# Attention stage of a decoder step in another order: stick-breaking heads first, in pairs

### What is the reference?

```python
h = rms_norm(x)                                   # (1024 prompt rows, 8 x 8 sample rows) x 1024, all float32
qa,ka,va (12 heads), qb,kb,vb (8 heads), ga, gb = split(h @ w_in)      # head size 64
# mixer A: 3 groups of 4 heads, (window, dilation) = (128,1), (512,4), (2048,16): 129 keys per query
o_a = sum_g softmax_weight_g * softmax(qa.k/8 + rel_bias) @ va
# mixer B: stick-breaking, strictly causal, 8 heads
z = qb.kb/8 + b_h
a = sigmoid(z) * product over later keys of (1 - sigmoid(z))
o_b = a @ vb                                      # sample queries: 2,048 paged keys and 8 new ones
x += w_out(sigmoid(ga) * (o_a @ w_branch_a) + sigmoid(gb) * (o_b @ w_branch_b))
mem_k, mem_v = rms_norm(memory) @ w_ck, rms_norm(memory) @ w_cv        # 256 memory rows, 4 heads
x += cross_attention(rms_norm(x), mem_k, mem_v);  x += squared_relu_mlp(rms_norm(x));  y = rms_norm(x)
```

### What does the change do?

Stick-breaking heads come first, two heads (a pair) at a time. The scores of a pair are issued in turn from the two halves of 64 partitions, into four banks (0 to 3). The turned tiles are written into the banks that the head's scores came from. The value products of the two heads of a pair alternate between the two 64-column halves of the array. The page sweep runs in four chunks, one for each pair, with the key pages and the value pages of a chunk in two cache buffers each; the carried product goes from chunk to chunk. A gate unit is issued in two halves, and its sigmoid is applied as it leaves PSUM. The four window heads follow, with two sets of three banks. The sample group's window scores and values come last, with the memory products among them. The four window biases have a buffer each; the last one (`wb[3]`) shares its place with the sweep's scratch rows. The order on GpSimd follows this. The diff, cut; SBUF places, PSUM banks and semaphores that only move are left out.

```diff
-        jobs = [("w", h) for h in range(HPG)] + [("b", h) for h in range(SBH)]
-        NJ = len(jobs)
-        chunks_of = {"w": [range(0, 4), range(4, 8), range(8, 11)], "b": [range(0, 4), range(4, 8)]}
-        turn_chunks = [(n, x) for n in range(NJ) for x in range(len(chunks_of[jobs[n][0]]))]
...
-        GATE_JOBS = 8
+        PAIRS = SBH // 2
...
@@ -524,18 +528,17 @@
             def window_bias(h):
                 for g in range(3):
                     at = sum(WKEYS[0:g])
-                    gp.dma_start(wb[h % 2][:, at:at + WKEYS[g]], lines(h, SEG[g][0], (SHIFT[g], P), (1, WKEYS[g]))
-                                 ).then_inc(s_wb[h % 2], 16)
+                    gp.dma_start(wb[h][:, at:at + WKEYS[g]], lines(h, SEG[g][0], (SHIFT[g], P), (1, WKEYS[g]))).then_inc(s_wb[h], 16)
...
             def cache_load(n):
                 if n >= 4:
                     gp.wait_ge(s_cu, n - 3)
                 dst = cache[:, n % 4, :]
-                if n < 8:
+                if n >= 16:
                     c = window_columns[n % 4]
-                    gp.dma_start(dst[:, 0:c.stop - c.start], (kwin if n < 4 else vwin)[:, c]).then_inc(s_c[n % 4], 16)
+                    gp.dma_start(dst[:, 0:c.stop - c.start], (kwin if n < 20 else vwin)[:, c]).then_inc(s_c[n % 4], 16)
                 else:
-                    pool, m = (kpool, n - 8) if n < 16 else (vpool, n - 16)
+                    pool, m = (kpool if n % 4 < 2 else vpool), 2 * (n // 4) + n % 2
                     for x in range(2):
                         gp.indirect_dma_start(out=dst[:, x * 512:(x + 1) * 512], out_offset=None, in_=pool,
                                               in_offset=bass.IndirectOffsetOnAxis(ap=idx[:, 2 * m + x:2 * m + x + 1], axis=0)
...
-
+            gp.wait_ge(s_idx, 1)
             gp.wait_ge(s_v, NVU)
-            window_bias(1)
-            for h in range(2, HPG):
-                cache_load(2 * h - 4)
-                cache_load(2 * h - 3)
-                gp.wait_ge(s_Sr, h - 1)
-                window_bias(h)
-
+            for n in range(4):
+                cache_load(n)
             for src, at, n, s in ((k1, 0, 2, 8), (k2, 2, 2, 2), (k3, 4, 2, 1), (kb, 6, 4, 8)):
                 nc.gpsimd.tensor_copy(kown[:, at:at + n, 0:OWN], src[:, :, S0:S0 + OWN * s:s])
                 last = nc.gpsimd.tensor_copy(kown[:, at:at + n, OWN:TOK], src[:, :, 0:NQ])
             last.then_inc(s_ko, 1)
             gp.wait_ge(s_ko, 1)
-            gp.dma_start(k_own, kown).then_inc(s_out, 16)
-            for n in range(4, 8):
+            gp.dma_start(k_own, kown).then_inc(s_kst, 16)
...
-            gp.wait_ge(s_idx, 1)
-            for n in range(8, 13):
+            for n in range(6, 8):
+                cache_load(n)
+            window_bias(1)
+            for n in range(8, 12):
+                cache_load(n)
+            gp.wait_ge(s_kst, 16)
+            window_bias(2)
+            for n in range(12, 18):
                 cache_load(n)
 
             gp.wait_ge(s_mem, 16)
@@ -578,10 +581,13 @@
                 if k < KT - 1:
                     link(last)
             last.then_inc(s_msq, 1)
-            for n in range(13, NCL):
+            gp.wait_ge(s_za, CHUNKS)
+            window_bias(3)
+            for n in range(18, NCL):
                 cache_load(n)
-            gp.wait_ge(s_zV, 1)
             gp.dma_start(kcT, kmem).then_inc(s_kc, 16)
+            gp.wait_ge(s_S, scores_done("w", 3))
...
-            def sweep_values():
-                pe.wait_ge(s_ze, 4)
-                for m in range(8):
-                    cache_wait(pe, 16 + m)
+            def sweep_turn(c):
+                pe.wait_ge(s_za, c + 1)
+                if c == 0:
+                    pe.transpose(bank(7)[0:NQ, 256:256 + P], zb[0][:, 0:NQ], ident[:, :])
+                at = NQ if c == 0 else 0
+                for p in range(4):
+                    last = pe.transpose(bank(5)[:, P * p:P * (p + 1)], zb[c % 2][:, at + P * p:at + P * (p + 1)], ident[:, :])
+                last.then_inc(s_zt, 1)
+
+            def sweep_values(c):
+                pe.wait_ge(s_ze, c + 1)
+                for m in range(2):
+                    cache_wait(pe, 4 * c + 2 + m)
                     for x in range(2):
                         for j in range(4):
                             at = 64 * (2 * m + x) + 16 * j
-                            last = pe.matmul(bank(2)[32 * j:32 * (j + 1), 0:P], zT[:, at:at + 32],
-                                             cache[:, m % 4, SBW * x + P * j:SBW * x + P * (j + 1)], start=(m == 0 and x == 0), stop=False)
+                            last = pe.matmul(bank(7)[32 * j:32 * (j + 1), 0:P], zT[c % 2][:, at:at + 32],
+                                             cache[:, 2 + m, SBW * x + P * j:SBW * x + P * (j + 1)],
+                                             start=(c == 0 and m == 0 and x == 0), stop=False, skip_group_check=True)
                     last.then_inc(s_cu, 1)
...
-            def gate_units(i):
-                if i:
-                    pe.wait_ge(s_ge, i)
-                load_wait(pe, L[f"g{i}"])
-                for x in range(2):
-                    last = unit(bank(7)[:, TOK * x:TOK * (x + 1)], [block(L[f"g{i}"], 8 * x + k) for k in range(KT)],
-                                [own[:, k, :] for k in range(KT)])
-                last.then_inc(s_g, 1)
-
...
+
+            def gate_half(i, x):
+                if x == 0:
+                    if i:
+                        pe.wait_ge(s_ge, i)
+                    load_wait(pe, L[f"g{i}"])
+                last = unit(bank(4)[:, TOK * x:TOK * (x + 1)], [block(L[f"g{i}"], 8 * x + k) for k in range(KT)],
+                            [own[:, k, :] for k in range(KT)])
+                if x == 1:
+                    last.then_inc(s_g, 1)
...
+            def pair_scores(p):
+
+                if p:
+                    turned_wait("b", 2 * p - 1)
+                for c in range(2):
+                    for e in range(2):
+                        f = slice(HD * e, HD * (e + 1))
+                        last = pe.matmul(bank(2 * e + c)[:, :], q[f, 6 + p, 0:OWN], kb[f, p, S0 + 512 * c:S0 + 512 * (c + 1)],
+                                         start=True, stop=True)
+                last.then_inc(s_S, 1)
+
+            def window_scores(h):
...
+                    pe.wait_ge(s_ze, CHUNKS)
+                for c in range(2):
+                    pe.matmul(bank(3 * e + c)[:, :], q[f, j, 0:OWN], k1[f, j, S0 + 512 * c:S0 + 512 * (c + 1)], start=True, stop=True)
+                pe.matmul(bank(3 * e + 2)[:, 0:256], q[f, 2 + j, 0:OWN], k2[f, j, S0:S0 + 256], start=True, stop=True)
+                pe.matmul(bank(3 * e + 2)[:, 256:384], q[f, 4 + j, 0:OWN], k3[f, j, S0:S0 + OWN], start=True, stop=True,
+                          skip_group_check=True).then_inc(s_S, 1)
+
+            def turn(kind, h):
+
+                pe.wait_ge(s_a, heads_read(kind, h))
+                src, first = (beta, 2 * (h % 2)) if kind == "b" else (sw, 3 * (h % 2))
+                for x, tiles in enumerate(TURN_TILES[kind]):
+                    for i, t in enumerate(tiles):
+                        last = pe.transpose(bank(first + x)[:, P * i:P * (i + 1)], src[:, h % 2, P * t:P * (t + 1)], ident[:, :])
+                    last.then_inc(s_t, 1)
...
+            def pair_values(kind, j):
...
+                turned_wait(kind, 2 * j + 1)
...
+                for x, (v, t, b, i) in enumerate(rows):
+                    for e in range(2):
+                        h = 2 * j + e
+                        out = bank(6)[HD * e:HD * (e + 1), P * j:P * (j + 1)]
+                        last = pe.matmul(out[:, i], v[:, t, HD * h:HD * (h + 1)], turned[:, e, b, i], start=(x == 0),
+                                         stop=(x == len(rows) - 1), skip_group_check=True)
                 last.then_inc(s_V, 1)
...
-            between = {0: [lambda: sample_scores(0)], 1: [lambda: sample_scores(1)], 2: [lambda: sample_scores(2)],
-                       3: [lambda: sample_scores(3)], 4: [sweep_new, sample_turn], 5: [sample_values, lambda: sweep_scores(0)],
-                       6: [sample_rows_turn, lambda: sweep_scores(1)], 7: [lambda: sweep_scores(2), sweep_turn_new, memory_sums],
-                       8: [lambda: sweep_scores(3)], 9: [sweep_turn], 10: [sweep_values, memory_keys],
-                       11: [sweep_rows_turn, memory_values]}
             pe.wait_ge(s_ve, NVU - 2)
             pe.wait_ge(s_qe, 10)
-            scores(0)
-            gate_units(0)
-            scores(1)
+            pair_scores(0)
+            sweep_new()
             pe.wait_ge(s_ve, NVU)
-            for n in range(NJ):
-                if 0 < n < GATE_JOBS:
-                    gate_units(n)
-                turn(n)
-                if n + 2 < NJ:
-                    scores(n + 2)
-                for step in between[n]:
-                    step()
-                if n == HPG:
```

(203 more changed lines are left out.)

345 lines of the change are left out of this document (125 added, 220 removed).

### Where does the old version spend its time?

How to read it: one execution, slowest core, us unless ns; L and a number is a source line. 1 busy time by engine, 2 the same in 40 slices (tenths; PEclk the granted TensorE clock), 3 DMA queues, 4 the chain that set the end, 5 groups by cost and what they waited for, 6 DMA issues and landing times.

```text
span 564.5 us, 8395 instructions; the slowest of 8 cores (557.1 to 564.5 us)
## 1 busy us (share of the span) xinstructions
PE 501.2 (89%) x3679; PEld 448.1 (79%) x3679; DVE 180.1 (32%) x334; ACT 137.1 (24%) x200; POOL 110.7 (20%) x153
## 2 busy tenths in 40 slices
PE   0699999999999999799985966599997999999996
PEld 0498999999998887486674834478996999999996
DVE  4894120332112002325433457202425433310001
ACT  2925610133221102124632356001012100000000
POOL 8741000010000003400307984500010100000000
PEclk9999999999999999798977978789996999999999
DMA  7775982477040004995636454424699588867801
GB/s 204 228 241 124 198 149 76 147 262 232 9 150 1 0 1 53 296 319 216 203 126 175 125 191 136 125 85 164 235 308 349 210 278 276 290 228 289 298 2 39
DMA packets 18180, 99.33 MB, mean 176 GB/s; under 512 B 3752, under 2 KB 3792, under 8 KB 9468
## 3 DMA queue, kind: packets, MB, share of 16 engines
q1 hardware_dynamic: 11088, 74.55, 38.6%
q0 software_dynamic: 6416, 17.48, 11.4%
q10 hardware_dynamic: 640, 6.76, 6.2%
HBM read 96.19 MB, written 8.04 MB: 185 GB/s over the span
## 4 chain that ended last, share of the span: by engine, by line
PE 72%; DMA 10%; POOL 6%; ACT 5%; DVE 3%; issue 3%; another core or an unknown queue 1%; ACTq 0%; DVEq 0%; SPq 0%
PE psum L946 16%; PE psum L687 16%; PE psum L1035 11%; PE psum L654 9%; PE psum L603 7%; DMA WK<-bias_lines 5%; PE psum L622 4%; POOL XR L540 3%; DMA KR<-in_hot 2%; PE psum L912 2%; DMA ring<-in_w_stream 2%; POOL XR L576 1%; POOL XR L577 1%; PE psum L874 1%; PE psum L887 1%
## 5 line engine op out<-in xcount | busy, mean ns | idle before, releaser
L603 PE MATMUL psum<-own,ring 128*128 128x136 f32 x416 | 53.1, 287 | 0.6 <-DMA ring<-in_w_stream 0.6
L603 PEld LDWEIGHTS psum<-own,ring 128*128 128x128 f32 x416 | 50.9, 195 | 1.4 <-DMA ring<-in_w_stream 0.9
L687 PE MATMUL psum<-wH_region,hH_region 128*128 128x256 f32 (+1 forms) x144 | 48.8, 339 | 0.0
L687 PE MATMUL psum<-wH_region,hL_region 128*128 128x256 f32 (+1 forms) x144 | 48.7, 338 | 0.0
L687 PE MATMUL psum<-ring_low,hH_region 128*128 128x256 f32 (+1 forms) x144 | 48.5, 337 | 0.0
L946 PE MATMUL psum<-HR,ring 128*128 128x136 f32 x384 | 45.0, 279 | 0.8 <-issue 0.8
L946 PEld LDWEIGHTS psum<-HR,ring 128*128 128x128 f32 x384 | 44.7, 190 | 0.9 <-issue 0.9
L1245 ACT ACTIVATE HR<-xr 128x136 f32<-128x136 f32 x24 | 7.6, 317 | 146.9 <-DVE xr L1492 146.9
L595 POOL TENSOR_TENSOR HR<-HR 128x136 f32<-128x136 f32 x18 | 8.5, 472 | 153.8 <-ACT HR L1245 153.4
L1284 DVE TENSOR_TENSOR ring_low<-ring,wH_region 128x2048 fp32r<-128x2048 f32 x10 | 22.9, 2287 | 46.7 <-ACT wH_region L1074 46.7
L1074 ACT CAST wH_region<-ring 128x2048 fp32r<-128x2048 f32 x10 | 19.0, 1899 | 62.4 <-PE psum L654 31.9
(11 more groups left out here) (261 smaller groups left out, 869.7 us busy)
## 6 DMA issues: line engine op xcount, KB each, us to landing
ring<-in_w_stream SPq DMA_DIRECT2D x50, 1024.0 KB, 6.7
VR<-in_w_stream SPq DMA_DIRECT2D x16, 1024.0 KB, 5.8
HR<-in_x_slots SPq DMA_DIRECT2D x8, 516.0 KB, 6.0
out_kept<-in_win ACTq DMA_DIRECT2D x2, 2040.0 KB, 30.3
XR<-in_kwin POOLq DMA_DIRECT2D x3, 512.0 KB
XR<-in_vwin POOLq DMA_DIRECT2D x3, 512.0 KB
RS<-bias_lines POOLq DMA_DIRECT2D x2, 512.0 KB, 8.2
WK<-bias_lines POOLq DMA_DIRECT2D x2, 512.0 KB, 11.4
```

Source lines behind the costliest of these rows:

```text
L603: last = pe.matmul(out, w, rhs[k], start=(k == 0), stop=(k == len(weights) - 1))
L687: last = pe.matmul(out, h, r, start=(k == 0 and x == 0), stop=(k == KT - 1 and x == 2))
```

### What were the times without the change?

| | us |
|---|---|
| median of 3 runs | 570.09 (568.37 to 575.23) |
| the profiled execution, its own time | 566.6 |
| its span on the slowest core (7) | 564.5 |
| spans of the other cores | 557.1 to 562.9 |
| TensorE busy in the span | 501.2 (89%) |
| VectorE, ScalarE, GpSimd busy | 180.1, 137.1, 110.7 |

### Did it help?

Change in run time: -6.4%.

| | before | after |
|---|---|---|
| median of 10 runs, side by side | 580.26 us | 536.69 us |
| ratio, 95% interval | | 0.936 (0.9295 to 0.9426) |
| the profiled execution, its own time | 566.6 us | 532.57 us |
| its span on the slowest core | 564.5 us | 530.6 us |
| attention stage on TensorE in that span | 171.2 us | 138.1 us |

In some executions of any kernel here the cores of one die run at a lower clock and the time is some per cent longer, so the ratio, and every time of a kernel from here on, is taken over the other executions alone: by them the change took 533.7 us (median of 8). The ratio times 570.09 us gives 533.6 us. The stage gives 33.2 of the 33.9 us that the span is shorter. From here "stage" means the time on TensorE from the first score product of the attention to the end of its last product ahead of the tail.

The account below looks back on a forecast made before the run. TensorE was taken to bound the attention stage; savings of 22, 8, 8 and 5 us sum to 43 us, less about 6 us, net 37 us: 570 becomes 533 us, 8 times in 10 between 518 and 549 us.

Parts of the forecast that it names:

- TensorE sets the pace, and waits inside a serial order are 32 us: Attention stage, 225 to 380 us: TensorE busy 122.9 of 155 us, other engines 54 to 64 us; 32 us are waits.
- About 10 us of the 32 stay, since each chunk's pages have a whole pair of time to arrive: TensorE's waits in the attention stage: gate halves and earlier pages leave about 10 of 32 us idle, 22 us saved.
- Scores in both halves of the partitions save 8 us of TensorE's time: Stick-breaking scores, 15.8 us, issued from both partition halves: if the halves overlap they cost half, 8 us saved.
- Values in both column halves save 8 us: Value products, 21.1 us, using both column halves: weight loads keep the gain under a half, 8 us saved.
- A higher clock gives 5 us: TensorE's clock, 0.85 over the attention stage: a denser stage should be granted more, 5 us saved.
- These savings add up: Waits 22, scores 8, values 8 and clock 5 us sum to 43 us on TensorE's path, net 37 us.
- About 6 us given back at the end of the stage, by the chain of window heads: End of attention stage: four window heads without gate units to fill, last window bias issued late; about 6 us lost.
- GpSimd in program order becomes the pace: Rival: gathers, biases and squares delay chunks and last window heads, halves don't overlap; about 572 us; within 2% given 0.05.

### Why the time came out as predicted while parts of its sum were wrong

**The main cause.** The change made the kernel 6.4% faster (ratio 0.936, 0.9295 to 0.9426; 533.7 us), and its new order of work alone is enough for nearly all of that. With the same order, but the two heads of a pair kept apart, so that the halves of the array no longer work at once on their scores and hardly on their values, the kernel took 534.75 us, a ratio to the kernel before of 0.9391 (0.9348 to 0.9434). Between the kernel before and that one TensorE's idle time in the attention stage falls from 32.1 to 12.1 us, and its busy time from 139.1 to 128.7 us, mostly because fewer products run at the lower clock (2.2 us of it is overlap that is left between the values of two heads). The largest single part is pages that come in time: TensorE waited 17.5 us for gathered pages in the kernel before and 5.9 us in that one, and with half of the gathers left out of the kernel before, it took 549.6 instead of 568.7 us, though it kept its old order.

That doesn't make the sharing worthless. It cuts 12.1 us off TensorE's busy time, and in the changed kernel 9.4 us of idle time stand against it, nearly all in front of pages. With three quarters of the gathers left out, sharing was worth 11 us (534.45 to 523.52 us). With the values of a pair issued head after head and its scores still in turn, which undoes the smaller part of the sharing, the kernel took 541.21 us, more than with the heads kept apart: TensorE was busy 8 us longer than in the changed kernel, and its page waits stayed at 14.5 us. The kernel with the heads apart had luck here, as its longer scores moved VectorE's scan off the first chunk's gathers (the third of them took 0.95 instead of 2.79 us), and the first pair waited 5.9 instead of 8.9 us for pages.

**"TensorE sets the pace, and waits inside a serial order are 32 us": right.** Its busy time was 122.9 of 155 us. The stage gave 33.2 of 33.9 us of the shorter span.

**"About 10 us of the 32 stay, since each chunk's pages have a whole pair of time to arrive": the step that failed.** With the 6 us that were set apart for the end of the stage, 16 us of idle time were forecast, and 21.5 us stayed. 15.3 us of them are waits for key pages, in the first pair (8.9 us) and in the third (6.4 us). A pair takes only 15.5 us once its products share the array. For the third pair GpSimd needed 14.6 us of that to issue eight gathers and a window bias (a gather costs it 1.2 us with the gap behind it where nothing disturbs it, but one took 2.85 us beside a scan on VectorE), and TensorE could use the last of the key pages only 9.6 us after that. That each chunk had a pair's time was true; that this was enough was never worked out. With three quarters of the gathers left out, the kernel took 523.52 us, ratio 0.9139, and the pair phase fell from 82.2 to 69.4 us.

**"Scores in both halves of the partitions save 8 us of TensorE's time": right.** 15.8 us became 8.0 us. The Trainium skill, page "TensorEngine Tiling (Array Packing)", section "Tiling Modes", says that different tiles can load weights and multiply in parallel. The trace agrees: eight instructions took 1.99 us where four had taken 1.98 us.

**"Values in both column halves save 8 us": about right.** They fell from 22.5 us to 9.8 us. By what one head and one pair take in the stretches at full clock (1.35 and 1.36 us for stick-breaking heads, 1.67 and 1.68 us for window heads) the values are 17.5 us before and 8.8 us in the changed kernel, so sharing saves 8.7 us, and the other 4.0 us is the clock.

**"A higher clock gives 5 us": right in size.** Of the 22.6 us that TensorE is busy less, 7.8 us are the shared scores and 8.7 us the shared values; 6.1 us are left, the 4.0 us of the values among them. That no run separates. The mean granted clock of the stage rose only from 0.86 to 0.88, as the page waits pull it down: 0.50 from 233 to 242 us, right behind the first wait. With the heads kept apart it was 0.93.

**"These savings add up": wrong, and the hit at 533 us is partly luck.** In the two profiled executions the parts come to 33.2 us (10.6 us of idle time, 22.6 us of busy time), where 37 us were forecast: the idle time was 5.5 us too good, the other terms 1.6 us too small. The ratio of 0.936 puts the saving at 36.5 us, and its interval is 7 us wide. Above all, the parts don't stand apart from each other. The order alone, with the heads kept apart, brings the stage from 171.2 to 140.8 us; the 12.1 us of busy time that sharing takes off after that shorten it by only 2.7 us. So the sum had the sharing at 16 us on top of the order, where 2.7 us came, and the order at 21 us, where 30.4 us came.

**"About 6 us given back at the end of the stage, by the chain of window heads": right in size.** The window phase is idle 5.3 us of 55.9 us; the last window bias, which was suspected, isn't among its waits.

**"GpSimd in program order becomes the pace": the rival was right for part of the stage.** With the turned tiles of a stick-breaking head sent through one bank, which put 0.68 us of wait back into each of the eight turns, the kernel took 532.86 us, ratio 0.9312, no more than the change: the third pair's page wait shrank from 6.4 to 2.5 us. With one window bias moved behind the gathers of the third chunk, the third pair waited for no page and the fourth 12.9 us, and the kernel took 542.43 us. It didn't undo the gain, as the kernel before waits for pages too.

What stays open: whether GpSimd's time to issue or the transfers' place in its queue weighs more; how much later the pages come because a gather is issued beside a scan of VectorE; and what of the first pair's 8.9 us is the weight stream running beside the first gathers (the DMA engines are 0.99 busy there). None was tried alone.

### What carries over to other kernels?

Before a bound engine's work is shortened, work out the turnaround of every buffer that is refilled once per round: from its release to the landing of its next content, with all that the issuing engine has in front. If that turnaround is longer than the shortened round, the saving comes back as a wait, and at a lower clock. A term of a sum is only worth its size while the others leave it on the path; to learn what each one is worth, take it out with the rest in place, and once more with the suspected new bound removed. Then look in the trace at what else the edit moved: here a longer group of scores also shifted a scan on another engine, and with it the gathers.

### What did the runs show of the hardware?

Two score products in the upper half of the partitions, issued behind two in the lower half, still overlapped fully: 1.99 us for all four, in turn or head after head. With a product over the whole array between them they came apart, to 1.98 and 1.98 us, the second 0.32 us behind the start of the product between. Products in the two column halves overlapped partly when issued head after head: 2.34 us for a pair, beside 1.36 us in turn and 1.35 us for each of two heads on their own.

After a wait of 6.1 and one of 2.7 us TensorE was granted 0.50, the lower level of 1.2 GHz, for the next work: 16 instructions of a gate unit took 4.00 us instead of 2.02 us.

A gather of page rows took GpSimd 0.95 to 1.05 us to issue in most places, and 2.70 to 2.85 us where a scan of 2.29 us began on VectorE just ahead of it. In the kernel after, the third gather of the first chunk was such a one on all eight cores, and in the kernel with the heads kept apart on none, as the scan began later there and fell on a gather of value pages.

Pages behind window biases on GpSimd's queue came late: the fourth chunk's pages, issued from 281.62 to 287.69 us behind 1.4 MB of biases, weren't used before 302.68 us, 15.0 us after the last issue, beside 9.6 us for the third chunk's behind 0.7 MB in the kernel after. How much of the difference the biases make isn't shown. The Trainium skill, page "DMA: Bandwidth & Descriptors", section "Two DMAs through the same engine are not ordered", says that descriptors within one queue of one DMA engine start in order. The run agrees with it, but doesn't show the queue itself.
